# A projection's 640 token columns cut into 512 and 128 instead of 320 and 320 (one transformer layer, fp32 by three products)

## The chip, the cores and the metric

The kernel runs on one core of a Trainium2 chip. The metric is device time in microseconds (us) for one launch. TensorE does the matrix products, ScalarE (ACT) and VectorE (DVE) the elementwise work, SyncE (SP) issues every load and store; GpSimd does almost nothing.

## What is computed

One layer of a hybrid backbone for 128 prompt tokens and 512 latent tokens, with the same weights for both groups: a SwiGLU feed-forward block (FFN), a mixer of two branches (an mLSTM matrix memory and a grouped-query attention), and a second SwiGLU block. Everything is float32.

```python
def swiglu(h, w_in, w_out):
    a, b = jnp.split(h @ w_in, 2, axis=-1)
    return (jax.nn.silu(a) * b) @ w_out

def trunk_layer(x, mod, n_pre, n_post, f_in, f_out, mix_w, ctx):
    sh0, sc0, g0, sh1, sc1, g1, sh2, sc2, g2 = jnp.split(mod, N_MOD, axis=-1)
    h = rms_norm(x, n_pre[0]) * (1 + sc0) + sh0
    x = x + 0.5 * g0 * rms_norm(swiglu(h, f_in[0], f_out[0]), n_post[0])
    h = rms_norm(x, n_pre[1]) * (1 + sc1) + sh1
    y, st = token_mixer(h, *mix_w, ctx)
    x = x + g1 * rms_norm(y, n_post[1])
    h = rms_norm(x, n_pre[2]) * (1 + sc2) + sh2
    x = x + 0.5 * g2 * rms_norm(swiglu(h, f_in[1], f_out[1]), n_post[2])
    return x, st
```

D_MODEL is 1024 and D_FF 2816. `token_mixer` multiplies h by one wide input matrix, runs the two branches, and has one projection per branch, a gate, and an output projection.

## The kernel before

Activations lie transposed: 128 channels on the partitions, all N = 640 tokens (128 of the prompt, then 512 latent ones) along the free axis, so an activation of 1024 channels is 8 chunks of 128 x 640. Every projection takes its weights in tiles of 128 output channels. A weight tile (128 x 8 x 128) comes in by one DMA to one of four `raw` buffers. ACT rounds it to `whi` (type float32r, a float32 with a short mantissa), DVE takes the rest as `wlo = raw - whi`. The activation is split in the same way into hi and lo (`h_hi`, `h_lo`; `g_hi`, `g_lo`; `m_hi`, `m_lo`). A float32 product is then three float32r products: whi with hi, whi with lo, wlo with hi.

`project(t, nk, hi, lo)` makes one output tile. For each channel chunk k, and in it for each half h of the tokens, it issues these three matmuls (lines 416, 417, 418). Each matmul names its own stationary operand, and the trace shows one weight load (LDWEIGHTS, engine PEld) for every matmul, also where two in a row use the same `whi`. The two halves go to two PSUM banks: `half_out(slot, h)` is columns 0 to 319 of bank 2 * slot + h. Tiles use slots 0 and 1 in turn, so ACT or DVE can empty one (`both(slot)`, a view of 2 x 320 columns in two banks) while TensorE fills the other. Slot 2 serves the sums over channels.

`project_two` (lines 434 to 436) does the same for the first two tiles behind each normalisation: it goes through the chunks as they come ready, the second tile five chunks behind the first.

The text below calls one k of `project` or `project_two`, with its six matmuls, a k-step. Each FFN has 44 input tiles of 8 chunks and 8 output tiles of 22 chunks (in three phases of 8, 8 and 6); the mixer has 77 tiles of 8 chunks: 2 x (352 + 176) + 616 = 1672 k-steps.

Other matmuls that cut the tokens in halves: `stats_y` (line 467), `stats` (475) and `qk_stats` (658), which sum squares over channels with plain float32 operands. A plain float32 matmul of the program stands in the trace as two MATMUL instructions with a weight load each. The modulation vectors (lines 446 and 457), the transposes (546, 709) and the attention (698 scores, 719 values) have shapes of their own.

The order on every engine is the order of the code; semaphores join the engines: `raw_free` (a `wlo` is there), `ev` (a slot has been emptied), `tile_done` (a tile's last matmul). SP loads a `raw` buffer when the tile that was in it has been split.

Of the kernel before, what the change touches and what calls it, by code (L numbers as in the profile page):

```python
# [24 lines left out]
TP, TS = 128, 512  # L25
N = TP + TS
# [1 line left out]
BANK_A = 2  # L28
LN_EXP = "natural_log_exp_and_others"
NT = N // P  # L30
HALF = N // 2
DFF = 2816
NJ = DFF // P
PHASES = (8, 8, 6)
# [1 line left out]
H, DK, DV = 8, 64, 128  # L36
# [48 lines left out]
def build(nc, a):  # L85
    ctx = ExitStack()
    with ctx:
# [10 lines left out]
        def place(name, shape, dt=F32):  # L98
            t = at(name, shape, dt, cur[0])
            cur[0] += -(-int(np.prod(shape[1:])) * 4 // 32) * 32  # L100
            return t
# [23 lines left out]
        sq = [place(f"sq{s}", [P, N]) for s in range(2)]  # L125
# [60 lines left out]
        ident, ones_d, ones_h, swap = (cst[:, n * P:(n + 1) * P] for n in range(4))  # L186
# [6 lines left out]
        psum = ctx.enter_context(nc.psum_tensor("psum", [P, 8, 512], F32))  # L193

        def half_out(slot, h):
            return psum[:, 2 * slot + h, 0:HALF]

        def qk(n):
            return ak[:, n, :] if n < NKC else aq[:, n - NKC, :]

        def both(slot):
            return psum[:, 2 * slot:2 * slot + 2, 0:HALF]

        def flat(slot):
            return psum[:, 2 * slot:2 * slot + 2, :].rearrange("p b n -> p (b n)")

        def halves(t):
            return t.rearrange("p (h n) -> p h n", h=2)
# [195 lines left out]
        def _(pe):  # L404
            mm, tp = pe.matmul, pe.transpose

            def project(t, nk, hi, lo, ready=None, first=0):
                pe.wait_ge(raw_free, t.n + 1 + RAWS)
                pe.wait_ge(ev[t.slot], t.pair)
                for k in range(nk):  # L410
                    if ready is not None:
                        pe.wait_ge(ready, first + k + 1)
                    for h in range(2):
                        cols = slice(h * HALF, (h + 1) * HALF)
                        out = half_out(t.slot, h)
                        mm(out, whi[t.slot][:, k, :], hi[:, k, cols], start=(k == 0), stop=False)  # L416
                        mm(out, whi[t.slot][:, k, :], lo[:, k, cols], start=False, stop=False)  # L417
                        last = mm(out, wlo[t.slot][:, k, :], hi[:, k, cols], start=False, stop=(k == nk - 1))  # L418
                last.then_inc(tile_done, 1)

            def project_two(t0, t1, ready, first):
                for t in (t0, t1):
                    pe.wait_ge(raw_free, t.n + 1 + RAWS)
                    pe.wait_ge(ev[t.slot], t.pair)
                for step in range(KC + LAG):
                    if step < KC:
                        pe.wait_ge(ready, first + step + 1)
                    for t, k in ((t0, step), (t1, step - LAG)):
                        if not 0 <= k < KC:
                            continue  # L430
                        for h in range(2):
                            cols = slice(h * HALF, (h + 1) * HALF)
                            out = half_out(t.slot, h)
                            mm(out, whi[t.slot][:, k, :], h_hi[:, k, cols], start=(k == 0), stop=False)
                            mm(out, whi[t.slot][:, k, :], h_lo[:, k, cols], start=False, stop=False)
                            last = mm(out, wlo[t.slot][:, k, :], h_hi[:, k, cols], start=False, stop=(k == KC - 1))
                        if k == KC - 1:
                            last.then_inc(tile_done, 1)
# [21 lines left out]
            def stats_y(n):  # L460
                for part, src in enumerate((rb, sq[(KC - 1) % 2])):
                    if part == 0:
                        pe.wait_ge(sq_sum, (KC - 2) * (n + 1))
                    else:
                        pe.wait_ge(ysq_in, KC * (n + 1))
                    for h in range(2):
                        last = mm(half_out(2, h), ones_d, src[:, h * HALF:(h + 1) * HALF],
                                  start=(part == 0), stop=(part == 1))
                last.then_inc(ystat_mm, 1)

            def stats(n):
                for k in range(KC):
                    pe.wait_ge(sq_in, 8 * n + k + 1)
                    for h in range(2):
                        last = mm(half_out(2, h), ones_d, sq[k % 2][:, h * HALF:(h + 1) * HALF],
                                  start=(k == 0), stop=(k == KC - 1))
                    last.then_inc(stat_mm, 1)

# [6 lines left out]
            for k in range(KC):  # L485
                if k >= 2:
                    pe.wait_ge(x_ev[k % 2], k // 2)
                for c in range(NT):
                    last = tp(flat(k % 2)[:, c * P:(c + 1) * P], xtok[:, c, k * P:(k + 1) * P], ident)
# [83 lines left out]
            for s, (d, c) in enumerate(STATES):  # L573
# [6 lines left out]
                for g in range(H):  # L580
                    j, hh = g // 2, g % 2
                    last = mm(psum[hh * DK:(hh + 1) * DK, 2 * (s % 2) + j // 2, (j % 2) * (DV + 1):(j % 2 + 1) * (DV + 1)],
                              sa[s % 2][:, g * DK:(g + 1) * DK], vt[:, c, g, :], start=True, stop=True)
# [67 lines left out]
            def qk_stats(n):  # L651
                t = Tile(T_MIX + L_AK + n)
                pe.wait_ge(ev[t.slot], t.pair + 1)
                if n >= 1:
                    pe.wait_ge(qk_rb, n)
                    pe.wait_ge(rope, n)
                for h in range(2):
                    mm(half_out(2, h), ones_h, sq[n % 2][:, h * HALF:(h + 1) * HALF], start=True, stop=True)
                mm(psum[:, 6, :], swap, qk(n)[:, TP:N], start=True, stop=True).then_inc(qk_st, 1)

            for l in range(L_AV, L_MO):
# [4 lines left out]
                if l == L_AK + 1:  # L666
                    pe.wait_ge(ck_in, 48)
                    pe.wait_ge(tr_ev, 14)
                    for g in range(KVH):
                        last = tp(psum[:, 7, g * PAST:(g + 1) * PAST], ck2[:, g, :, :].rearrange("s r d -> s (r d)"), ident)  # L670
                    last.then_inc(ck_t, 1)
                if l == L_AQ + 3:
                    pe.wait_ge(rope_out, NKC)
                    pe.wait_ge(ck_ev, 1)
                    for n in range(NKC):
                        last = tp(psum[:, 7, n * P:(n + 1) * P], ak[:, n, 0:P], ident)
# [72 lines left out]
            for k in range(KC):  # L749
                pe.wait_ge(x_upd, 2 * KC + k + 1)  # L750
                for c in range(NT - 1):
                    last = tp(flat(c)[:, k * P:(k + 1) * P], x[:, k, c * P:(c + 1) * P], ident)
            last.then_inc(ot, 1)
            pe.wait_ge(oe[0], 1)
            for k in range(KC):
                last = tp(flat(0)[:, k * P:(k + 1) * P], x[:, k, (NT - 1) * P:N], ident)
# [4 lines left out]
        def _(act):  # L761
            fn, copy = act.activation, act.copy
# [123 lines left out]
            for l in range(L_AV):  # L886
                t = Tile(T_MIX + l)
                done(t)
                if l == L_GATE:
                    split(t.plus(2))  # L890
                    act.wait_ge(ld_row, 48)
                    for q, dst in enumerate((gi, gf, gi, gf)):
                        last = fn(halves(dst[:, q // 2, :]), psum[32 * q:32 * q + H, 2 * t.slot:2 * t.slot + 2, 0:HALF],
                                  ACT.Identity, bias=gbias[:, q:q + 1])
                elif l < L_MK:
                    last = fn(halves(mq[:, l - L_MQ, :]), both(t.slot), ACT.Copy, scale=DK ** -0.5)
                elif l < L_MV:
                    last = copy(halves(mk[:, l - L_MK, :]), both(t.slot))
                else:
                    jb = 4 + l - L_MV  # L900
                    if jb >= 6:
                        act.wait_ge(tr_done, jb - 1)
                    last = copy(halves(sa[jb % 2][:, :]), both(t.slot))
                last.then_inc(ev[t.slot], 1)
                if l > L_GATE:
                    split(t.plus(2))
                else:
                    act.wait_ge(row_d, 1)
                    fn(t1[:, :, :], t1[:, :, :], ACT.Exp, scale=-1.0).then_inc(row_a, 1)
                    act.wait_ge(row_a, 1)  # L910
                    fn(t1[:, :, :], t1[:, :, :], ACT.Ln, bias=epsc[0:H, 1:2]).then_inc(row_a, 1)
                if l == L_MK - 1:
                    act.wait_ge(row_d, ROW_END)
                    fn(ar[:, :, :], ar[:, :, :], ACT.Exp).then_inc(row_a, 1)
                    fn(t1[:, :, :], t1[:, :, :], ACT.Exp).then_inc(row_a, 1)
                    fn(gf[:, :, :], gf[:, :, :], ACT.Exp).then_inc(row_a, 1)
                    fn(gm[:, :, :], gm[:, :, :], ACT.Exp, scale=-1.0).then_inc(row_a, 1)
# [40 lines left out]
            for l in range(L_AV, L_MO):  # L958
                t = Tile(T_MIX + l)
                done(t)  # L960
                if l < L_AK:
                    last = copy(halves(sa[(l - L_AV) % 2][:, :]), both(t.slot))
                else:
                    n = l - L_AK
# [4 lines left out]
                    last = fn(halves(sq[n % 2][:, :]), both(t.slot), ACT.Square)  # L969
# [43 lines left out]
            for l in range(L_MO, L_END):  # L1013
                t = Tile(T_MIX + l)
# [631 lines left out]
```

## Time and profile before

| | before |
|---|---|
| times of the runs shown | 2150.05 and 2152.16 us, median 2151.11 |
| span of the profiled execution | 2145.6 us |
| TensorE matmul (PE) busy | 2052.6 us, 96% |
| TensorE weight load (PEld) busy | 1882.3 us, 88% |
| DVE busy | 953.0 us, 44% |
| ACT busy | 649.5 us, 30% |
| DMA, mean over the span | 76 GB/s |

The profiled execution's span runs from its first to its last instruction; the runs' median is 5.5 us above it. Busy times of PE and PEld overlap, since a weight load runs beside the matmul ahead of it. A matmul's own duration in the trace holds its way through the array, so that neighbours overlap; the distance from one start to the next is what it costs in a stream.

### The profile page before, as it was taken

The numbers are of one execution on the slowest core, as the hardware profiler recorded it, in microseconds if no ns is written. First come the engines' busy times: TensorE is split into PE (matmuls) and PEld (weight loads), VectorE is DVE, ScalarE is ACT, GpSimd is POOL, SyncE is SP. The second block draws the span as 40 slices with busy tenths as digits, with TensorE's granted clock in tenths as the row PEclk, the third lists the DMA queues.
The fourth block names the chain that finished last, engine by engine and source line by source line (L and its number), as shares of the span: only waits on it lengthen the run. The fifth ranks groups of instructions, "written<-read, shape, count | busy, mean of one in ns | idle before, by whom it ended". The sixth has DMA issues, their size and how long they took to land.

```text
span 2145.6 us, 31313 instructions
## 1 busy us (share of the span) xinstructions
PE 2052.6 (96%) x12760; PEld 1882.3 (88%) x12760; DVE 953.0 (44%) x1577; ACT 649.5 (30%) x1131; POOL 0.2 (0%) x4
## 2 busy tenths in 40 slices
PE   6999999999789899999899999999997999999997
PEld 6999999999589766689567779999996999999996
DVE  5755665425842553424466653223236221222225
ACT  3322221123532132224434433222156222221233
POOL 0000000000000000000000000000000000000000
PEclk9999999999899855589689999999998999999997
DMA  7344444224212000023000002222220222222221
GB/s 308 128 136 144 153 137 136 93 66 150 88 59 69 11 0 1 0 86 126 20 1 1 1 1 69 79 70 79 75 73 30 79 77 71 79 69 78 79 59 49
DMA packets 45382, 162.64 MB, mean 76 GB/s; under 512 B 7753, under 2 KB 10331, under 8 KB 44515
## 3 DMA queue, kind: packets, MB, share of 16 engines
q1 hardware_dynamic: 45283, 161.24, 22.9%
q8 instruction: 71, 1.16, 0.2%
q14 instruction: 28, 0.23, 0.0%
HBM read 154.54 MB, written 6.03 MB: 75 GB/s over the span
## 4 chain that ended last, share of the span: by engine, by line
PE 89%; DVE 6%; ACT 2%; issue 1%; DMA 1%; SPq 0%; DVEq 0%; ACTq 0%
PE psum L416 21%; PE psum L418 21%; PE psum L417 21%; PE psum L719 4%; PE psum L698 3%; PE psum L623 3%; PE psum L709 2%; PE psum L626 2%; PE psum L596 2%; PE psum L457 1%; PE psum L446 1%; DVE x L1108 1%; DVE macc L1137 1%; PE psum L699 1%; PE psum L609 1%
## 5 line engine op out<-in xcount | busy, mean ns | idle before, releaser
L416 PE MATMUL psum<-h_hi,whi 128*128 128x320 f32 x2288 | 715.0, 312 | 12.5 <-DVE wlo L1073 10.4
L417 PE MATMUL psum<-h_lo,whi 128*128 128x320 f32 x2288 | 709.2, 310 | 0.0
L418 PE MATMUL psum<-h_hi,wlo 128*128 128x320 f32 x2288 | 709.1, 310 | 0.0
L1073 DVE TENSOR_TENSOR wlo<-raw,whi 128x1024 fp32r<-128x1024 f32 x213 | 260.8, 1225 | 901.4 <-ACT whi L767 901.4
L416 PEld LDWEIGHTS psum<-h_hi,whi 128*128 128x128 f32 x2288 | 431.7, 189 | 16.0 <-DVE wlo L1073 10.9
L417 PEld LDWEIGHTS psum<-h_lo,whi 128*128 128x128 f32 x2288 | 431.7, 189 | 1.9 <-issue 1.9
L418 PEld LDWEIGHTS psum<-h_hi,wlo 128*128 128x128 f32 x2288 | 431.5, 189 | 0.0
L767 ACT CAST whi<-raw 128x1024 fp32r<-128x1024 f32 x213 | 222.4, 1044 | 427.2 <-PE psum L418 410.1
L416 PE MATMUL psum<-g_hi,whi 128*128 128x320 f32 x704 | 218.1, 310 | 1.2 <-DVE g_lo L1200 1.2
L417 PE MATMUL psum<-g_lo,whi 128*128 128x320 f32 x704 | 217.5, 309 | 0.0
L418 PE MATMUL psum<-g_hi,wlo 128*128 128x320 f32 x704 | 217.5, 309 | 0.0
L1137 DVE SCALAR_TENSOR_TENSOR macc<-mw,silc,macc 128x512 f32<-128x512 f32 x210 | 142.7, 746 | 0.0
L416 PEld LDWEIGHTS psum<-g_hi,whi 128*128 128x128 f32 x704 | 132.2, 188 | 1.7 <-DVE g_lo L1200 1.7
L417 PEld LDWEIGHTS psum<-g_lo,whi 128*128 128x128 f32 x704 | 132.2, 188 | 0.0
L418 PEld LDWEIGHTS psum<-g_hi,wlo 128*128 128x128 f32 x704 | 132.1, 188 | 0.0
L719 PE MATMUL psum<-sb,av 128*64 128x128 f32 x672 | 96.7, 290 | 1.5 <-DVE sb L1483 1.5
L719 PEld LDWEIGHTS psum<-sb,av 128*64 128x64 f32 x672 | 74.6, 142 | 13.2 <-issue 4.2
L416 PE MATMUL psum<-m_hi,whi 128*128 128x320 f32 x256 | 79.1, 309 | 0.0
L417 PE MATMUL psum<-m_lo,whi 128*128 128x320 f32 x256 | 79.1, 309 | 0.0
L418 PE MATMUL psum<-m_hi,wlo 128*128 128x320 f32 x256 | 79.1, 309 | 0.0
L845 ACT ACTIVATE sa<-psum 128x640 f32<-128x640 f32 x44 | 31.0, 705 | 151.3 <-PE psum L418 148.4
L698 PE MATMUL psum<-ak,aq 64*128 64x512 f32 x128 | 76.6, 680 | 0.0
(208 smaller groups left out, 2103.1 us busy)
## 6 DMA issues: line engine op xcount, KB each, us to landing
raw<-in_w_ffn_in SPq DMA_DIRECT2D x88, 512.0 KB, 3.3
raw<-in_w_mix SPq DMA_DIRECT2D x77, 512.0 KB, 3.4
mw<-in_w_mod SPq DMA_DIRECT2D x28, 768.0 KB, 4.4
raw<-in_w_ffn_out SPq DMA_DIRECT2D x32, 512.0 KB, 3.5
mw<-in_w_mod SPq DMA_DIRECT2D x4, 2048.0 KB, 19.5
mw<-in_w_mod SPq DMA_DIRECT2D x14, 512.0 KB, 3.5
raw<-in_w_ffn_out SPq DMA_DIRECT2D x16, 384.0 KB, 3.2
x_keep<-x SPq DMA_DIRECT2D x1, 2560.0 KB, 8.6
```

What stands on the lines that cost most here:

```text
L416: mm(out, whi[t.slot][:, k, :], hi[:, k, cols], start=(k == 0), stop=False)
L417: mm(out, whi[t.slot][:, k, :], lo[:, k, cols], start=False, stop=False)
L418: last = mm(out, wlo[t.slot][:, k, :], hi[:, k, cols], start=False, stop=(k == nk - 1))
L596: last = mm(bc[:, :, hh, :], sel1[:, 2 * j + hh, :], nm[:, :, tok], start=True, stop=True)
L623: last = mm(out, sa[n % 2][:, (2 * d + hh) * P:(2 * d + hh + 1) * P], vt[:, c, 2 * j + hh, :], start=True, stop=(c == 0))
L626: last = mm(out, qw[half, n % 2, d, :], cs[half, d, c - 1, j, :], start=False, stop=True)
L698: mm(psum[:, 4 * s, :], q, ak[half, key, TP:N], start=True, stop=True)
L709: last = tp(psum[:, bank, o * P:(o + 1) * P], sa[s][:, b * P:(b + 1) * P], ident)
L719: last = mm(psum[s * HD:(s + 1) * HD, 4 * s + 3, 3 * P:4 * P], av[:, v, (m // 2) * HD:(m // 2 + 1) * HD], sb[s][:, b * P:(b + 1) * P], sta ...
L767: copy(whi[t.slot][:, :, :], raw[t.raw][:, :, :]).then_inc(w_hi, 1)
L1073: tt(wlo[t.slot][:, :, :], raw[t.raw][:, :, :], whi[t.slot][:, :, :].bitcast(F32), ALU.subtract).then_inc(raw_free, 1)
L1137: last = stt(acc, w[:, k, :], by, acc, ALU.mult, ALU.add)
```

## The change

The two halves are no longer 320 and 320 columns: `PARTS` makes the first 512 and the second 128. In PSUM the first part now fills a bank, and the second takes columns 0 to 127 of the next, so that the 640 results are contiguous; `both(slot)` becomes a view of the 640 columns as 2 x 320, still with the shape that the instructions of ACT and DVE expect. The halves of the three sums change with it.

```diff
-HALF = N // 2
+PARTS = (slice(0, TS), slice(TS, N))
...
         def half_out(slot, h):
-            return psum[:, 2 * slot + h, 0:HALF]
+            return psum[:, 2 * slot + h, 0:PARTS[h].stop - PARTS[h].start]
...
         def both(slot):
-            return psum[:, 2 * slot:2 * slot + 2, 0:HALF]
+            return halves(flat(slot)[:, 0:N])
...
                     for h in range(2):
-                        cols = slice(h * HALF, (h + 1) * HALF)
+                        cols = PARTS[h]
                         out = half_out(t.slot, h)
                         mm(out, whi[t.slot][:, k, :], hi[:, k, cols], start=(k == 0), stop=False)
                         mm(out, whi[t.slot][:, k, :], lo[:, k, cols], start=False, stop=False)
...
                     for h in range(2):
-                        last = mm(half_out(2, h), ones_d, src[:, h * HALF:(h + 1) * HALF],
+                        last = mm(half_out(2, h), ones_d, src[:, PARTS[h]],
                                   start=(part == 0), stop=(part == 1))
...
-                        last = mm(half_out(2, h), ones_d, sq[k % 2][:, h * HALF:(h + 1) * HALF],
+                        last = mm(half_out(2, h), ones_d, sq[k % 2][:, PARTS[h]],
...
-                    mm(half_out(2, h), ones_h, sq[n % 2][:, h * HALF:(h + 1) * HALF], start=True, stop=True)
+                    mm(half_out(2, h), ones_h, sq[n % 2][:, PARTS[h]], start=True, stop=True)
...
-                        last = fn(halves(dst[:, q // 2, :]), psum[32 * q:32 * q + H, 2 * t.slot:2 * t.slot + 2, 0:HALF],
+                        last = fn(halves(dst[:, q // 2, :]), both(t.slot)[32 * q:32 * q + H],
```

`project_two` has the same edit as `project`. No instruction is added, removed or moved on any engine; on PE the shapes alone change. One k-step in `project` on PE before, inside the first FFN's input tiles (psum is the output, `h_hi` and `h_lo` the activation, the last number the token columns):

```order
L416 MATMUL psum<-h_hi,whi_66 128x320
L417 MATMUL psum<-h_lo,whi_66 128x320
L418 MATMUL psum<-h_hi,wlo_68 128x320
L416 MATMUL psum<-h_hi,whi_66 128x320
L417 MATMUL psum<-h_lo,whi_66 128x320
L418 MATMUL psum<-h_hi,wlo_68 128x320
```

And the same k-step in the change:

```order
L416 MATMUL psum<-h_hi,whi_66 128x512
L417 MATMUL psum<-h_lo,whi_66 128x512
L418 MATMUL psum<-h_hi,wlo_68 128x512
L416 MATMUL psum<-h_hi,whi_66 128x128
L417 MATMUL psum<-h_lo,whi_66 128x128
L418 MATMUL psum<-h_hi,wlo_68 128x128
```

Each still brings its own weight load of 128 columns; three long matmuls and three short ones stand where six equal ones stood.

## Rows read from the trace of the kernel before

**Rows 1.** The page's first line, and its chain that ended last, by engine.

```profile
span 2145.6 us, 31313 instructions
...
PE 89%; DVE 6%; ACT 2%; issue 1%; DMA 1%; SPq 0%; DVEq 0%; ACTq 0%
```

**Rows 2.** Groups by line and form, PE: shapes, count | busy us, mean ns | idle before.

```profile
L416 PE MATMUL psum<-h_hi,whi 128*128 128x320 f32 x2288 | 715.0, 312 | 12.5 <-DVE wlo L1073 10.4 <-DVE hmt L1419 1.3 <-ACT ha L988 0.6
...
L416 PE MATMUL psum<-g_hi,whi 128*128 128x320 f32 x704 | 218.1, 310 | 1.2 <-DVE g_lo L1200 1.2
...
L416 PE MATMUL psum<-m_hi,whi 128*128 128x320 f32 x256 | 79.1, 309 | 0.0
...
L434 PE MATMUL psum<-h_hi,whi 128*128 128x320 f32 x96 | 34.7, 361 | 19.2 <-DVE h_lo L1088 19.2
```

**Rows 3.** Windows: PE busy us (instructions), granted clock, DMA share, GB/s.

```profile
1750.00:1850.00 100.00, 100.00 (x684) 1.00 0.24 74
```

**Rows 4.** Timeline, steady `project`: start us, us, engine, line, operation.

```profile
400.01 0.31 PE L418 MATMUL psum<-g_hi,wlo 128*128 128x320 f32 x1
400.01 0.19 PEld L416 LDWEIGHTS psum<-g_hi,whi 128*128 128x128 f32 x1
400.15 0.31 PE L416 MATMUL psum<-g_hi,whi 128*128 128x320 f32 x1
400.16 0.19 PEld L417 LDWEIGHTS psum<-g_lo,whi 128*128 128x128 f32 x1
```

**Rows 5.** Chain that ended last, in order of time: start us, us, what.

```profile
20.80 14.30 PE psum L446 x128
35.10 2.16 PE psum L467 x8
37.25 7.14 PE psum L446 x64
44.40 1.80 PE psum L457 x16
```

**Rows 6.** Timeline, `project_two` after a wait, nothing running on TensorE.

```profile
59.71 0.19 PEld L434 LDWEIGHTS psum<-h_hi,whi 128*128 128x128 f32 x1 [0.88 <-DVE h_lo L1088]
59.71 0.41 PE L434 MATMUL psum<-h_hi,whi 128*128 128x320 f32 x1 [0.62 <-DVE h_lo L1088]
59.82 0.19 PEld L435 LDWEIGHTS psum<-h_lo,whi 128*128 128x128 f32 x1
59.96 0.31 PE L435 MATMUL psum<-h_lo,whi 128*128 128x320 f32 x1
```

**Rows 7.** Timeline, attention scores: plain float32 of 512 columns, then 128.

```profile
1102.42 0.29 PEld L698 LDWEIGHTS psum<-ak,aq 64*128 64x128 f32 x2 [0.17 <-issue]
1102.42 1.12 PE L698 MATMUL psum<-ak,aq 64*128 64x512 f32 x2
...
1102.95 0.19 PEld L699 LDWEIGHTS psum<-akc,aq 64*128 64x128 f32 x1 [0.24 <-issue]
...
1103.38 0.19 PEld L699 LDWEIGHTS psum<-akc,aq 64*128 64x128 f32 x1 [0.24 <-issue]
```

**Rows 8.** Timeline, PE, `project_two` at half clock.

```profile
57.09 0.47 PE L434 MATMUL psum<-h_hi,whi 128*128 128x320 f32 x1
...
57.89 0.47 PE L434 MATMUL psum<-h_hi,whi 128*128 128x320 f32 x1
```

**Rows 9.** Windows of all engines: PE, PEld, DVE, ACT, POOL busy, clock, DMA.

```profile
24.00:34.00 10.00, 10.00 (x92) 10.00 (x91) 8.72 (x14) 4.31 (x6) 0.00 (x0) 1.00 0.99 412
1110.00:1290.00 180.00, 177.90 (x1074) 128.24 (x1072) 114.19 (x265) 72.09 (x215) 0.00 (x0) 1.00 0.00 1
```

**Rows 10.** Waits: who waited for whom, us in total, times, longest.

```profile
ACT whi L767 <- PE psum L418: 410.1, 82, 7.8
...
PE psum L434 <- DVE h_lo L1088: 19.2, 10, 5.5
...
PE psum L457 <- DVE macc L1137: 5.3, 2, 3.4
```

More of the change, by code:

```diff
@@ L431, in project_two @@
                         for h in range(2):
-                            cols = slice(h * HALF, (h + 1) * HALF)
+                            cols = PARTS[h]
                             out = half_out(t.slot, h)
```

## Prediction

> **What bounds the kernel now.** I read the chain that ended last first: PE holds 89% of it, DVE 6%, ACT 2% [rows 1]. The reader should see that almost every microsecond of the span is TensorE's, so the change, which touches nothing but the shapes of TensorE's matmuls, acts straight on the end. Next the groups of instructions by line: line 416 stands 2288 + 704 + 256 times, line 434 another 96 times [rows 2]. That is 3344 matmuls of one of three kinds, two per k-step, so 1672 k-steps, as the tile counts give, and 10032 matmuls of 320 columns in all. TensorE's idle time ahead of them is 12.5 us and 19.2 us [rows 2]: they run back to back. The waits say the same from the other side: ACT waits 410.1 us for PE to finish with a `whi` [rows 10]. So ACT, DVE and the loads have room, and what counts is the distance from one matmul's start to the next.
>
> That distance comes from a window that holds only projections: 684 matmuls in 100 us at full clock [rows 3]; the window cuts one or two matmuls at its ends, so 100 / 682 = 146.6 ns. The timeline shows how it is made up [rows 4]: a matmul starts at 400.01 and at 400.15, and each time a weight load starts within 0.01 us behind it. That load belongs to the next matmul. So one load runs beside each matmul, and the next matmul can start when both the columns of the one before have gone in and its own load is over.
>
> At half clock the distance between the same matmuls is (57.89 - 57.09) / 3 = 0.267 us [rows 8], which is 320 columns at 1.2 GHz, one column per cycle. At 2.4 GHz 320 columns would be 133.3 ns; the measured 146.6 holds 13.3 ns more, and no row of this kernel says whether these come once per matmul or grow with the columns, since all float32r matmuls have 320.
>
> **What a weight load costs.** Two places tell. Behind a wait, with nothing running, two loads of 128 columns start at 59.71 and 59.82 [rows 6]: the second starts when the first is in, 0.11 us later. The first matmul, issued at 59.71, lasts 0.41 us in place of 0.31: it too waits 0.10 us for its weights. And the modulation matmuls, plain float32 with 128 columns moving and a load of 128 columns for each, come at 14.30 / 128 = 111.7 ns, 7.14 / 64 = 111.6 ns and, line 457, 1.80 / 16 = 112.5 ns [rows 5] at full clock [rows 9]. There the column stream itself takes about as long (a plain float32 matmul takes two cycles per column: line 467 needs 2.16 / 8 = 270 ns for 320 [rows 5]), so 112 is an upper bound on a load beside a short matmul, and 0.11 a direct reading.
>
> Can a load be done further ahead, during the long matmul? In the attention two plain float32 matmuls of 512 columns stand ahead of two of 128 [rows 7]. The load for the first short one starts at 1102.95, with the second long matmul, and is over long before that matmul's 0.43 us are; the load for the second short one starts only at 1103.38. TensorE holds one set of weights ahead, not two. A long matmul hides one load and no more.
>
> **The change, part by part.**
>
> The first term: three matmuls of 512 columns. Their 192 more columns cost 192 x 0.267 / 320 / 2 = 80 ns at full clock if the 13.3 ns are fixed: 146.6 + 80 = 226.6 ns. If they grow with the columns: 146.6 x 1.6 = 234.6 ns. If a long matmul had only the 3 ns that line 467 shows above its two cycles per column (270 against 266.7), it would be 213.3 + 3 = 216.3 ns. I take 226.6, since the plain float32 matmuls of 128 and 320 columns show an excess that does not grow with the columns, and keep both ends.
>
> The second term: three matmuls of 128 columns. Their columns need only 53.3 ns plus the excess, 66.6 at the most of a fixed one, but behind each starts a load of 0.11 us that belongs to the next matmul. So the next one starts after the load, not after the columns. I take 112 ns, the nearest row (a load of the same size beside a matmul of the same width); the lower end is 109, if the load is as quick as with nothing beside it.
>
> The sum of a k-step: before 6 x 146.6 = 879.6 ns; after 3 x 226.6 + 3 x 112 = 1015.8 ns, so 136.2 ns more. Times 1672 that is 227.7 us. The ends: 3 x 216.3 + 3 x 109 = 975.9, 96.3 ns more, 161 us; and 3 x 234.6 + 3 x 112 = 1039.8, 160.2 ns more, 268 us.
>
> The Trainium skill, page "TensorE: Matmul & The Clock Gate", section "LDWEIGHTS (loading the stationary operand)", gives a load as its columns over 1.2 GHz, 106.7 ns for 128, and so speaks against a short matmul with a load of its own; by it the k-step would be 3 x 226.6 + 3 x 106.7 = 999.9 ns and the sum 201 us. The rows agree with it to 0.11 us.
>
> Half clock: a few k-steps run at 1.2 GHz [rows 8]. There the long matmul would be 427 ns and the short one two times 107 = 213 by doubling, 3 x 640 = 1920 against 1600: 0.32 us each in place of 0.136. A dozen of these are 2 us more; I leave them in the range. The attention stretch, where many matmuls are short, and the modulation matmuls both stand at a granted clock of 1.00 [rows 9], so I take the same clock for the changed projections.
>
> Sums of squares (lines 467, 475, 658): plain float32 at two cycles per column, 270 ns for 320 [rows 5]. For 512 and 128 that is 427 + 3 and 112, together 542 against 540: nothing, since the short one's stream already lasts as long as a load. Evictions: `both(slot)` reads the same 640 columns, in instructions of the same shape; ACT and DVE wait for PE, so a few ns would be hidden. Gaps given back: TensorE waits 5.3 us for the modulation products and 19.2 us for `h_lo` [rows 10]. In slower k-steps the first shrinks, as DVE's work stays the same, and in `project_two` some of the extra time falls in waits; I take 5 us off.
>
> Sum: 2145.6 + 227.7 - 5 = 2368 us of span. The median of the runs shown is 5.5 us above the span, so 2374 us. Faster or slower by 2% (43 us) is about what a measurement of this kernel tells from no change.
>
> **The rivals.**
>
> *The load is hidden after all (no change).* If the short matmuls cost their columns and a fixed excess, 66.6 ns, a k-step is 3 x (226.6 + 66.6) = 879.6 ns: exactly as before, since the columns are the same, 2151 us. For it speaks that every load in a projection is hidden now. Against it stand the loads 0.11 us apart [rows 6] and the single load ahead [rows 7]. The point from which it decides is the short distance: above 66.6 ns the change loses.
>
> *Excess and load both gone (faster).* If the 13.3 ns are the price of loading beside a stream of 320 columns, and loads ran ahead during the 512, long and short would cost 216.3 and 53.3 + 3 = 56.3: 817.8 ns, 61.8 less per k-step, 103 us in all, 2048 us. It needs the load at half its price or two sets of weights ahead; against it the same rows. The Trainium skill, same page, section "Back-to-back issue gap", has the columns over 2.4 GHz plus 2.5 ns as the gap of an isolated matmul; that comes to about this case, and at 320 columns it would be 135.8 ns where the trace has 146.6.
>
> *The 146.6 ns are not the columns' but a floor of load and swap for float32r (much slower).* Then the short ones cost 146.6 and the long ones 216.3: 1088.7 ns, 209 more, 350 us, 2500 us. For it: the load starts to 0.14 us ahead of its matmul [rows 4]. Against it: the half-clock distance is the columns alone [rows 8].
>
> *A float32r matmul this narrow is run as plain float32*, in two instructions of 112 ns: 3 x 226.6 + 3 x 224 = 1351.8 ns, 472 more, 789 us, 2940 us. Nothing in the rows speaks for it; no narrow float32r matmul is there to exclude it.
>
> **How the numbers follow.** My forecast, loads bind the short matmuls and columns the long ones, has 0.86; hidden loads 0.04, faster 0.02, the floor 0.04, two instructions 0.04. The time is the forecast's own, 2374 us. Its ends are 2151.1 + 161 - 5 = 2307 and 2151.1 + 268 + 2 = 2421; with the gaps and half-clock steps either way I give 2300 to 2425, which leaves out the rivals' 0.14 and little of the forecast. Slower by over 2% are the forecast, the floor and the two instructions: 0.94; within 2% 0.04; faster 0.02.
>
> **What would show it.** In the changed kernel's timeline, within a k-step: three distances near 0.227 us, then three near 0.11, and beside each short matmul a load that starts with it and ends after its columns. A window of projections alone should hold 6 matmuls per 1.016 us, some 590 in 100 us. Distances of 0.235 in the long ones show that the excess grows with the columns, 0.216 that it goes; 0.07 in the short ones would make the prediction wrong, 0.147 would mean the floor, and twice the instructions on lines 416 to 418 the last rival. Lines 467, 475 and 658 should take the same time in sum. The clock should stay at full speed where it was.

## The result and the profile after

The changed kernel takes 2375.84 us (2375.05 to 2376.63) against 2151.11 us before: a ratio of 1.1059, 95% interval 1.1032 to 1.1086, slower. The forecast was 2374 us with a range of 2300 to 2425.

The page of the changed kernel, its first line, the engines' busy times and the chain that ended last by engine, answers to [rows 1]:

```profile
span 2373.3 us, 31313 instructions
...
PE 2290.4 (97%) x12760; PEld 1904.4 (80%) x12760; DVE 953.0 (40%) x1577; ACT 650.5 (27%) x1131; POOL 0.2 (0%) x4
...
PE 91%; DVE 4%; ACT 2%; issue 1%; DMA 1%; SPq 0%; ACTq 0%; DVEq 0%
```

TensorE's share of the chain rises from 89% to 91%, with the same 31313 instructions and 12760 matmuls; DVE's 953 us and ACT's 650 us are what they were. PE's busy time grows by 237.8 us and the span by 227.7, so the longer time is TensorE's. PEld falls from 88% to 80% of the span: a load is listed as 0.19 us, and at 0.147 us from one to the next the listed loads left no gap; now they pause under the long matmuls.

The groups by line and form of PE show the two shapes where [rows 2] had one:

```profile
L416 PE MATMUL psum<-h_hi,whi 128*128 128x512 f32 x1144 | 511.6, 447 | 7.7 <-DVE wlo L1073 5.8 <-DVE hmt L1419 1.3 <-ACT ha L988 0.6
...
L416 PE MATMUL psum<-h_hi,whi 128*128 128x128 f32 x1144 | 252.4, 221 | 0.0
...
L434 PE MATMUL psum<-h_hi,whi 128*128 128x512 f32 x48 | 24.4, 508 | 19.1 <-DVE h_lo L1088 19.0
```

1144 long and 1144 short make the 2288 of before: a narrow float32r matmul is still one instruction. The timeline of one k-step, matmuls and weight loads (as [rows 4]):

```profile
461.18 0.22 PE L416 MATMUL psum<-g_hi,whi 128*128 128x128 f32 x1
461.18 0.19 PEld L417 LDWEIGHTS psum<-g_lo,whi 128*128 128x128 f32 x1
461.24 0.28 PE L417 MATMUL psum<-g_lo,whi 128*128 128x128 f32 x1
461.29 0.19 PEld L418 LDWEIGHTS psum<-g_hi,wlo 128*128 128x128 f32 x1
461.35 0.27 PE L418 MATMUL psum<-g_hi,wlo 128*128 128x128 f32 x1
461.40 0.19 PEld L416 LDWEIGHTS psum<-g_hi,whi 128*128 128x128 f32 x1
461.46 0.44 PE L416 MATMUL psum<-g_hi,whi 128*128 128x512 f32 x1
461.51 0.19 PEld L417 LDWEIGHTS psum<-g_lo,whi 128*128 128x128 f32 x1
...
461.75 0.19 PEld L418 LDWEIGHTS psum<-g_hi,wlo 128*128 128x128 f32 x1
...
461.98 0.19 PEld L416 LDWEIGHTS psum<-g_hi,whi 128*128 128x128 f32 x1
462.21 0.22 PE L416 MATMUL psum<-g_hi,whi 128*128 128x128 f32 x1
462.21 0.19 PEld L417 LDWEIGHTS psum<-g_lo,whi 128*128 128x128 f32 x1
```

Read the loads: as in [rows 4], each starts beside the matmul ahead of the one it belongs to. The 0.19 us of each is the listed length, under long and short matmuls alike; what counts is the distance from one start to the next. Beside the three short matmuls they start at 461.18, 461.29 and 461.40, and the next at 461.51: 0.11 us each. Beside the three long ones they start at 461.51, 461.75 and 461.98, and the next at 462.21: 0.233 us each. The matmuls' own start times mislead behind a short one: line 417 is listed at 461.24, 0.06 us behind line 416, but its load, begun at 461.18, makes way for the next only at 461.29, so it lasts 0.28 us where the first lasts 0.22. The first long one, line 416 at 461.46, waits in the same way: 0.44 us in place of 0.39 or 0.40.

A k-step is 462.21 - 461.18 = 1.03 us. The window of projections alone gives it more finely (as [rows 3]; the line also has the other engines):

```profile
2200.00:2300.00 100.00, 100.00 (x587) 87.52 (x586) 23.89 (x24) 20.50 (x24) 0.00 (x0) 1.00 0.20 58
```

587 less the two that are cut by its ends: 6 x 100 / 585 = 1026 ns, against 880 before, at full clock.

The waits of PE (as [rows 10]) show what was given back:

```profile
PE psum L434 <- DVE h_lo L1088: 19.0, 10, 5.5
...
PE psum L416 <- DVE wlo L1073: 5.8, 2, 4.3
...
PE psum L457 <- DVE macc L1137: 1.2, 2, 0.8
```

The wait for the modulation products falls from 5.3 to 1.2 us and the idle time ahead of line 416 from 12.5 to 7.7 us: DVE, with the same work, had more time to be ready.

### The profile page after: what moved, and what is told of

It reads as the page before. It is cut to its first block, busy times and chain, and to the rows that moved or that the text cites. A ratio compares the mean times of both kernels' runs of the same rounds, so it can differ in the third digit from the quotient of the medians.

```text
span 2373.3 us, 31313 instructions
## 1 busy us (share of the span) xinstructions
PE 2290.4 (97%) x12760; PEld 1904.4 (80%) x12760; DVE 953.0 (40%) x1577; ACT 650.5 (27%) x1131; POOL 0.2 (0%) x4
## 4 chain that ended last, share of the span: by engine, by line
PE 91%; DVE 4%; ACT 2%; issue 1%; DMA 1%; SPq 0%; ACTq 0%; DVEq 0%
PE psum L417 23%; PE psum L418 23%; PE psum L416 23%; PE psum L719 4%; PE psum L698 3%; PE psum L623 2%; PE psum L709 2%; PE psum L626 2%; PE psum L596 2%; PE psum L457 1%; PE psum L446 1%; DVE x L1108 1%; PE psum L699 1%; PE psum L605 1%; PE psum L609 1%
## 5 line engine op out<-in xcount | busy, mean ns | idle before, releaser
L416 PE MATMUL psum<-h_hi,whi 128*128 128x512 f32 x2288 | 764.0, 334 | 7.7 <-DVE wlo L1073 5.8
L417 PE MATMUL psum<-h_lo,whi 128*128 128x512 f32 x2288 | 769.7, 336 | 0.0
L418 PE MATMUL psum<-h_hi,wlo 128*128 128x512 f32 x2288 | 765.5, 335 | 0.0
L417 PE MATMUL psum<-g_lo,whi 128*128 128x512 f32 x704 | 236.1, 335 | 0.0
L418 PE MATMUL psum<-g_hi,wlo 128*128 128x512 f32 x704 | 234.8, 334 | 0.0
L416 PE MATMUL psum<-g_hi,whi 128*128 128x512 f32 x704 | 233.4, 332 | 0.0
L417 PE MATMUL psum<-m_lo,whi 128*128 128x512 f32 (+1 forms) x256 | 85.9, 336 | 0.0
L418 PE MATMUL psum<-m_hi,wlo 128*128 128x512 f32 (+1 forms) x256 | 85.4, 334 | 0.0
L416 PE MATMUL psum<-m_hi,whi 128*128 128x512 f32 (+1 forms) x256 | 84.7, 331 | 0.0
```

## The experiments

Each edit is made to the changed kernel, except where it is said to be made to the kernel before. Each time is set against the kernel before as it ran beside it, so that median differs by a few us from the 2151.11 above.

### The cut at 384 and 256 columns

```diff
-PARTS = (slice(0, TS), slice(TS, N))
+CUT = 384
+PARTS = (slice(0, CUT), slice(CUT, N))
...
-            return psum[:, 2 * slot + h, 0:PARTS[h].stop - PARTS[h].start]
+            return psum[:, 2 * slot, 512 - CUT:512] if h == 0 else psum[:, 2 * slot + 1, 0:N - CUT]
...
-            return halves(flat(slot)[:, 0:N])
+            return halves(flat(slot)[:, 512 - CUT:512 - CUT + N])
```

> The cut is 384 and 256 columns. Theory (a matmul's distance to the next is the longer of its own columns and the next one's weight load, about 112 ns): with the excess read at 320 (13.3 ns) and at 512 (18 ns in the changed kernel) and a line between, 384 costs 160 + 15 = 175 ns and 256 costs 106.7 + 11.6 = 118 ns, both above the load, so a k-step is 3 x 293 = 880 ns as with equal halves: 2151 us, within 8. Rival (an unequal cut costs by its inequality, whatever the load does): a third of the change's 225 us, about 2226 us.

Measured: 2156.95 us against 2147.36 of the kernel before on the same chip, ratio 1.0052 (1.0036 to 1.0069): 9.6 us more, where the expectation allowed 8. The loads in the timeline:

```profile
460.39 0.19 PEld L417 LDWEIGHTS psum<-h_hi,whi 128*128 128x128 f32 x1
460.56 0.19 PEld L418 LDWEIGHTS psum<-h_lo,whi 128*128 128x128 f32 x1
460.68 0.19 PEld L419 LDWEIGHTS psum<-h_hi,wlo 128*128 128x128 f32 x1
460.80 0.19 PEld L417 LDWEIGHTS psum<-h_hi,whi 128*128 128x128 f32 x1
```

The first distance, 0.17 us, is that of 384 columns, the next two of 256. These cost 0.12 us each, more than a load, so the load stays hidden, and the cut costs half a per cent where its inequality would have asked for 3.5%. The small rest is real: a window of projections alone holds 677 matmuls in 100 us,

```profile
1980.00:2080.00 100.00, 100.00 (x679) 100.00 (x678) 27.16 (x28) 21.86 (x25) 0.00 (x0) 1.00 0.21 68
```

the two cut by its ends taken off, so a k-step is 6 x 100 / 677 = 886 ns, 6 more than with halves.

### The cut at 448 and 192 columns

The same edit with `CUT = 448`.

> The cut is 448 and 192 columns. Theory of the load: 448 costs 186.7 + 16.6 = 203 ns, 192 would cost 90 ns by its columns and costs the load's 112: 3 x 315 = 946 ns, 66 more than equal halves, 110 us over 1672 k-steps less some 8 given back in waits: 2253 us, within 10. Rival (cost by the inequality): two thirds of 225 us, about 2301 us. Rival (the loads are hidden): 2151 us.

Measured: 2240.37 us, ratio 1.0444 (1.0416 to 1.0472) to 2147.36: 93 us more, where 102 were expected, and just under the 2243 at which the expectation's margin began. The loads of a k-step:

```profile
2060.24 0.19 PEld L417 LDWEIGHTS psum<-g_hi,whi 128*128 128x128 f32 x1
2060.44 0.19 PEld L418 LDWEIGHTS psum<-g_lo,whi 128*128 128x128 f32 x1
2060.55 0.19 PEld L419 LDWEIGHTS psum<-g_hi,wlo 128*128 128x128 f32 x1
2060.66 0.19 PEld L417 LDWEIGHTS psum<-g_hi,whi 128*128 128x128 f32 x1
2060.77 0.19 PEld L418 LDWEIGHTS psum<-g_lo,whi 128*128 128x128 f32 x1
2060.98 0.19 PEld L419 LDWEIGHTS psum<-g_hi,wlo 128*128 128x128 f32 x1
2061.18 0.19 PEld L417 LDWEIGHTS psum<-g_hi,whi 128*128 128x128 f32 x1
```

192 columns cost 0.11 us like 128: the load binds both. 448 cost (2061.18 - 2060.77 + 2060.44 - 2060.24) / 3 = 0.203 us, as expected. A k-step is 0.94 us, not 0.946. The cost is not in proportion to the inequality of the cut: nearly nothing up to 256 columns, then a rise as the load keeps its 0.11 us while the columns leave.

### Long and short matmuls in turns

```diff
-                    for h in range(2):
-                        cols = PARTS[h]
-                        out = half_out(t.slot, h)
-                        mm(out, whi[t.slot][:, k, :], hi[:, k, cols], start=(k == 0), stop=False)
-                        mm(out, whi[t.slot][:, k, :], lo[:, k, cols], start=False, stop=False)
-                        last = mm(out, wlo[t.slot][:, k, :], hi[:, k, cols], start=False, stop=(k == nk - 1))
+                    for q, (w, x_) in enumerate(((whi, hi), (whi, lo), (wlo, hi))):
+                        for h in range(2):
+                            last = mm(half_out(t.slot, h), w[t.slot][:, k, :], x_[:, k, PARTS[h]],
+                                      start=(k == 0 and q == 0), stop=(k == nk - 1 and q == 2))
```

and the same in `project_two`.

> 512 and 128 as in the change, but long and short matmuls take turns in a k-step (long, short, long, short) instead of three long and then three short. Theory (one load ahead, beside the matmul before it): each short matmul still has a load beside it and nothing more ahead, so 3 x 232 + 3 x 112 ns stays and the time is the change's 2376 us, within 8. Rival (what costs is a row of short ones that drains the loads gathered under the long ones): a long one now stands ahead of each short one, the short ones cost their columns, 66 ns, and the time is about 2376 - 3 x 46 ns x 1672 = 2146 us.

Measured: 2369.54 us (2367.47 to 2372.56), ratio 1.1046 (1.1016 to 1.1076) to 2147.36; the change's 1.1059 lies in the same interval. A long matmul ahead of each short one does not help: only one load goes ahead, and the one beside the short matmul still takes its time. In the timeline the loads come in pairs, one at the start of the short matmul and one behind it:

```profile
2200.17 0.30 PEld L415 LDWEIGHTS psum<-h_lo,whi 128*128 128x128 f32 x2
2200.51 0.30 PEld L415 LDWEIGHTS psum<-h_hi,wlo 128*128 128x128 f32 x2
```

A pair of matmuls is 2200.51 - 2200.17 = 0.34 us, so a k-step is 1.02 us, as in the change to within 0.01. The window from 2200 to 2300 us, with 590 matmuls in place of 587, makes it some 5 ns shorter than the change's; the times do not tell that apart.

### Weight loads of 64 columns in two of three products

```diff
+            def products(out, t, k, nk, hi, lo, cols):
+                wide = (out, whi[t.slot][:, k, :], hi[:, k, cols])
+                if k < nk - 1:
+                    mm(*wide, start=(k == 0), stop=False)
+                mm(out[0:64], whi[t.slot][:, k, 0:64], lo[:, k, cols], start=False, stop=False)
+                last = mm(out[0:64], wlo[t.slot][:, k, 0:64], hi[:, k, cols], start=False, stop=False)
+                if k == nk - 1:
+                    last = mm(*wide, start=False, stop=True)
+                return last
```

`project` and `project_two` call it for each part. The kernel leaves out these two products for output channels 64 to 127 of each tile.

> 512 and 128 as in the change, but the second and third product (whi with lo, wlo with hi) load only 64 of the 128 weight columns, so that these two products are left out for output channels 64 to 127 of each tile; the columns that move are the same, and in a tile's last chunk the full product comes last. Theory of the load: a load of 64 columns takes 55 ns (seen in the attention), so of the three short matmuls two have a narrow load behind them and cost their columns, 67 ns, and one the full 112: 3 x 232 + 67 + 67 + 112 = 942 ns against 1027, 142 us less: about 2234 us. Rival (the short ones have a floor of 112 that is not the load's width): no change, 2376 us.

Measured: 2217.56 us, ratio 1.0331 (1.0304 to 1.0358) to 2147.36. The moving columns are the change's, and of its 225 us above the kernel before 70 are left: some 155 are gone. The loads, and two of the short matmuls that run beside them:

```profile
2050.74 0.22 PE L410 MATMUL psum<-g_hi,whi 128*128 128x128 f32 x1
2050.74 0.13 PEld L411 LDWEIGHTS psum<-g_lo,whi 128*64 128x64 f32 x1
...
2050.79 0.14 PEld L412 LDWEIGHTS psum<-g_hi,wlo 128*64 128x64 f32 x1
2050.85 0.22 PE L412 MATMUL psum<-g_hi,wlo 128*64 128x128 f32 x1
2050.85 0.19 PEld L410 LDWEIGHTS psum<-g_hi,whi 128*128 128x128 f32 x1
...
2050.96 0.14 PEld L411 LDWEIGHTS psum<-g_lo,whi 128*64 128x64 f32 x1
...
2051.20 0.13 PEld L412 LDWEIGHTS psum<-g_hi,wlo 128*64 128x64 f32 x1
...
2051.43 0.19 PEld L410 LDWEIGHTS psum<-g_hi,whi 128*128 128x128 f32 x1
```

Beside the short matmuls, the narrow loads take 0.05 and 0.06 us and the full one, from 2050.85, 0.11. What binds is the load of the next matmul and not the width of a matmul's own weights: the matmul at 2050.74 has all 128 weight columns and costs 0.05 us with a narrow load beside it, while the one at 2050.85 has 64 and costs 0.11 with a full load beside it. The short ones with a narrow load fall below the 67 ns expected, so the excess of 13.3 ns in that figure is not there at 128 columns; the kernel came out 16 us under the 2234.

### Weight loads of 96 columns

The same with 96 in place of 64: the two products are left out for output channels 96 to 127 of each tile.

> As the kernel with loads of 64 weight columns in the second and third product, now with 96 of 128 (left out: these two products for output channels 96 to 127 of each tile). Theory of the load: 128 columns take 107 to 111 ns and 64 take 55, so 96 take 80 to 84; two of the three short matmuls of a k-step then cost 84 instead of 112: 56 ns less in 1672 k-steps, 94 us, some 7 of it not seen since waits come back: about 2289 us, within 10. If it is not the load's length but a second, lower floor that the load of 64 fell under, the time is either the change's 2376 or the 2218 of 64 columns.

Measured: 2304.68 us, ratio 1.0729 (1.0713 to 1.0744) to 2149.09; between the two, as a cost in the load's length must be, though 6 us above the margin given.

```profile
2131.80 0.16 PEld L411 LDWEIGHTS psum<-g_lo,whi 128*96 128x96 f32 x1
2131.88 0.17 PEld L412 LDWEIGHTS psum<-g_hi,wlo 128*96 128x96 f32 x1
2131.96 0.17 PEld L411 LDWEIGHTS psum<-g_lo,whi 128*96 128x96 f32 x1
```

0.08 us for 96 columns. From the change's 2376 us at 128 weight columns to 2305 at 96 and 2218 at 64, the time falls by about 2.2 to 2.7 us per weight column: the load's length is the cost of the short matmul.

### The same narrow loads with equal halves

`products` with 64 weight columns in the kernel before, with the same products left out.

> Equal halves of 320 as in the kernel before, with loads of 64 of 128 weight columns in the second and third product (left out: these two products for output channels 64 to 127; in a tile's last chunk the full product comes last). Theory (at 320 the columns bind and the 13.3 ns above 320 / 2.4 belong to the column stream): no change, the time of the kernel before, within 6 us. Rival (the 13.3 ns are taken by the load that runs beside the stream): four of six matmuls have half the load beside them and lose half of it, 27 ns a k-step, about 44 us less.

Measured: 2140.66 us, ratio 0.9966 (0.9953 to 0.998) to 2149.09: 8 us less, a little outside "no change" and far from 44. The window of the last FFN:

```profile
1960.00:2060.00 100.00, 100.00 (x690) 95.14 (x689) 28.93 (x29) 22.35 (x26) 0.00 (x0) 1.00 0.21 68
```

6 x 100 / 688 = 872 ns a k-step in place of 880. Four of the six matmuls have the shorter load beside them, so half a load accounts for some 2 ns of a matmul's 13.3 above its columns. The rest does not go with the load's length; a fixed price per load is not excluded by this run. So halving four of six loads gives some 155 us where they bind and 8 us where they are hidden.

### The sums of squares alone

The sums keep 512 and 128, the projections go back to halves:

```diff
         def half_out(slot, h):
-            return psum[:, 2 * slot + h, 0:PARTS[h].stop - PARTS[h].start]
+            w = PARTS[h].stop - PARTS[h].start if slot == 2 else N // 2
+            return psum[:, 2 * slot + h, 0:w]
...
-                        cols = PARTS[h]
+                        cols = slice(h * (N // 2), (h + 1) * (N // 2))
```

`both` follows for slots 0 and 1.

> One part alone: the sums of squares (stats_y, stats, qk_stats) in 512 and 128 columns, the projections in equal halves as before. Theory: plain float32 takes two cycles per column, so the short matmul lasts as long as a load, and nothing changes: the time of the kernel before, within 5 us. Rival (the wide float32 matmul or the contiguous PSUM view costs something at the barriers): some us more.

Measured: 2146.11 us, ratio 0.9988 (0.9977 to 0.9999) to 2149.09: nothing, as expected.

### Equal halves in turns

The edit of "in turns" made to the kernel before.

> Equal halves of 320, but in a k-step the two halves take turns product by product, so that two matmuls in a row never add to the same PSUM bank. Taking turns made the 512 and 128 kernel 6 us faster (340 ns a pair against 342.5). If that came from two matmuls in a row on one bank costing 1 to 2 ns each, the halves gain 6 to 12 ns a k-step: 10 to 20 us less than before. If it came only from the order of long and short, no change, within 4 us.

Measured: 2148.21 us, ratio 0.9998 (0.9984 to 1.0012). No gain, and 684 matmuls stand in 100 us as in [rows 3]. So two matmuls in a row that add to the same PSUM bank cost nothing that these runs show. The 6 us that the expectation starts from are themselves not shown, as the intervals of the change and of the kernel in turns overlap.

## Why the prediction was right, and where it was not

**What bounds.** TensorE, and the distances of its matmuls: right. DVE, ACT and the loads from memory absorbed nothing but small waits.

**The short matmuls.** 112 ns forecast, 110 measured (461.18 to 461.51), and by cause: 96 and 64 weight columns cut them to 0.08 and 0.055 us, while 192 moving columns in place of 128 leave them at 0.11. One load ahead and no more: right, by the kernel with turns. All four rivals fall here: the short distance is neither 66 nor 56 nor 147 ns, and a narrow matmul is one instruction. The Trainium skill, page "TensorE: Matmul & The Clock Gate", section "LDWEIGHTS (loading the stationary operand)", gives a load as its columns over 1.2 GHz, by which I estimate 107, 80 and 53 ns for 128, 96 and 64 columns. The 0.110, 0.08 and 0.055 us of these runs agree with it.

**The long matmuls.** This step missed in size. The prediction took the 13.3 ns above the columns as fixed, 226.6 ns for 512. The timeline's three distances are 0.233 us, and the window gives 1026 / 3 - 110 = 232 ns, between that and the 234.6 of an excess in proportion. The ground given, that the plain float32 rows show an excess that does not grow, does not carry over to float32r; and one of these rows, 112 ns for 128 columns, has a load of 128 columns beside each matmul, so it is no clean reading of the columns. 5.4 ns by three by 1672 is 27 us too little. The Trainium skill, same page, section "Back-to-back issue gap", has the columns over 2.4 GHz plus 2.5 ns for an isolated matmul, by which I estimate 216 ns for 512 columns. The trace of this stream has 232.

**What came back.** This step was undersized too: 5 us were taken off. The k-step's 1026 - 880 = 146 ns on 1672 k-steps are 244 us, and the span grew by 227.7, so some 16 us came back. 4.1 of them are the wait for the modulation products, 4.8 the idle time ahead of line 416 with `h_hi`, and 1.2 that ahead of line 416 with `g_hi` [rows 2], which is gone. The other 6 are not tied to rows. The wait for `h_lo`, which the prediction also named, did not shrink (19.2 to 19.0 us).

So the total is closer than its terms, and that is luck: +27 us (long), 2 ns by three by 1672 = -10 us (short) and -11 us (what came back) nearly cancel, to the 5 us by which the span, 2373.3, is above the 2368 forecast. The step from span to median hides 3 more: it was put at 5.5 us and was 2.5.

**Clock, sums, evictions.** The sums cost nothing in the run that had them alone, and that run reads them through the contiguous view too. The eviction of line 845 takes 705 ns before and 707 after. The granted clock is 1.00 in every window shown above. The prediction's 1.00 for the attention holds from 1110 us on; ahead of that the clock was lower in both kernels, 0.61 from 1045 to 1097 us before and 0.64 from 1144 to 1192 us after. At half clock the steps of `project_two` go as forecast (427 and 213 ns): in the changed kernel the loads from 53.68 us on are 0.42 us apart beside a long matmul and 0.21 beside a short one.

## What to carry to other kernels

Where every matmul brings its own weight load, as in these runs, its cost is the longer of its own column stream and the next one's load; compare the two before cutting, and let no part be shorter than the load (here 0.11 us for 128 weight columns, so 256 moving columns are enough and 192 are not). The total of the columns alone does not tell: at 384 and 256 the same work costs half a per cent, at 512 and 128 10.6%. Read the loads' start times, not the matmuls', where matmuls are short: a short matmul is listed up to 0.06 us before its weights are in.

## What the runs showed that I had not expected

The time of a float32r matmul above its columns at 2.4 GHz grows with its width: some 2 ns at 128 columns (0.055 us less 53, beside a narrow load), 13 at 320, 203 - 187 = 16 at 448, 232 - 213 = 19 at 512. The length of the load beside it is a small part, since half the load takes only 2 ns away. What the rest is stays open. Of the five experiments that leave nothing out, none is faster than the kernel before by as much as 0.3%; equal halves stay the best of the cuts that ran.
